# Sparse layer: the key-value latent goes behind the first index scores, GpSimd applies the token factors, VectorE copies the output latents of the last two query tiles

## The chip, the core and the metric

The kernel runs on one core of a Trainium2 chip. The metric is the device time of one execution in microseconds, as the median of several runs. All data is float32, 512 tokens of width 1024.

## What is computed

The reference runs two transformer blocks, one after the other, on the same 512 tokens. The first has two kinds of attention and a mixture of experts; the second has a sparse latent attention (`dsa_mixer`), a feed-forward layer, a second attention (`nsa_mixer`) and another feed-forward layer. The change touches the sparse layer alone. Cut to what matters (`rmsnorm` divides by the root of the mean square over the last axis and multiplies by a gain):

```python
def dsa_mixer(h, rel_bias, w_in, g_q_lat, g_kv_lat, g_k_idx, w_uq, w_q_idx, w_uk, w_uv, w_o):
    c_q, c_kv, k_idx, w_idx = split(h @ w_in)              # widths 256, 128, 64, 8
    c_q, c_kv, k_idx = rmsnorm(c_q, g_q_lat), rmsnorm(c_kv, g_kv_lat), rmsnorm(k_idx, g_k_idx)
    q = einsum('btr,rhd->bthd', c_q, w_uq)                 # 8 heads of 128
    q_abs = einsum('bthd,chd->bthc', q, w_uk) * 128 ** -0.5
    q_idx = einsum('btr,rhd->bthd', c_q, w_q_idx)          # 8 index heads of 64
    def block(qa, qi, wi, t):                              # for each tile of 128 queries
        rel = relu(einsum('bqhd,bsd->bqhs', qi, k_idx))
        score = where(key_pos <= t, einsum('bqh,bqhs->bqs', wi, rel), NEG)
        _, sel = top_k(score, 128)
        c_sel = c_kv[sel]
        logits = einsum('bqhc,bqkc->bqhk', qa, c_sel) + rel_bias[rel_bucket(t - sel)]
        p = masked_softmax(logits, t - sel >= 0)
        return einsum('bqhk,bqkc->bqhc', p, c_sel)
    o = einsum('bthc,chd->bthd', o_lat, w_uv)
    return o @ w_o
```

## The kernel before

The five engines run programs written out by hand, each in its own order, and meet only at semaphores. Results of TensorE go to eight PSUM banks in a fixed rotation: `plan()` gives each group of matmuls a number, the number modulo 8 is its bank, and a group waits until the group eight numbers earlier has been read out (`g_free`). `mm_done` counts finished groups in this order, so an engine that waits for a group also waits for all groups with smaller numbers. `g_read` waits until a group has been read out. SyncE loads weights through a ring of four buffers; a buffer is loaded again when the last group that uses it is done (the second number of a `chunk`). A float32 matmul is two matmul records in the trace.

The normalisation of the sparse layer's latents is postponed. TensorE multiplies the gained but not normalised `x` (`hT`) with `w_in` (`latent`, L1758); ScalarE stores each latent's square (`d_sq`) and the latent times its gain. The sums of squares of `x` and of the four latent blocks come from one group (`stat_rows`, L1791), are turned to columns (`stat_cols`, L1812), and VectorE makes variances and reciprocal roots per token from them (L3101 to L3115, with a root on ScalarE at L2407). A factor per token becomes a row over all partitions by a matmul of ones with a diagonal (`token_row`, L1823). VectorE makes two of the diagonals (L3118) and GpSimd two (L1199). The rows are `k_row` for the index keys, `cq_row`, `ckv_row` and one for `x`.

TensorE's order before: two query latents, index latent, key-value latent, index weights, index queries with `stat_rows` between them, the two column groups, then `index_scores(1)` (L1849), two token rows, `index_scores(2)`, two token rows, `index_scores(3)`. Query tile 0 needs no selection, since it has only 128 keys. In `index_scores(qt)` each of the eight heads has a score matmul of 64 rows (L1244, a helper), which ScalarE reads out through a ReLU (`index_relu`, L2396), and an accumulation with the head's weight on a diagonal (L1846), which waits for that ReLU. The ReLU results lie in six buffers in `hT`.

VectorE then takes the tile's score, times `q_scale` and `k_row` (L3132), and finds the 128 largest in 16 rounds of MAX8 and MATCH_REPLACE8 (`top_rounds`, L3138 and L3139). Tiles 1 and 2 are done in one piece; of tile 3 nine rounds come before the attention, the other seven in every second of its first 14 steps (`last_top`). Between tiles 1 and 2 VectorE multiplies the query latents (L3149) and the key-value latent (L3151) with their token rows. TensorE waits for these three products (`s_dn`, L1858) ahead of the queries `dq`, the turned `ukT`, the absorbed queries `qabs` and the turned latent `ckvtok`.

`dsa_attention` runs 32 items (query tile outermost, then head) in steps. In step s TensorE makes the scores of item s (L1253), turns the probabilities of item s-2 (L1262) and multiplies the values of item s-3 (L1272); VectorE adds the bias and takes the maximum (L2555) and the reciprocal (L2562); ScalarE takes the exponential (L2081), multiplies by the reciprocal (L2087), copies the turned probabilities out (L2095) and then the output latent `o_lat` (L2099; both are `evac`, L2071). From step 19 on VectorE also finishes one block of `x` in each of eight steps (`x_normed`, L3090), and GpSimd adds the selection to the bias (L1209). From step 29 on the output heads (`heads_up`) follow on TensorE and ScalarE, and `heads_low` on VectorE.

Of the kernel before, what the change touches and what calls it, by code (L numbers as in the profile page):

```python
# [6 lines left out]
ALU = mybir.AluOpType  # L7
# [12 lines left out]
H = 8  # L20
# [100 lines left out]
def plan():  # L121
# [150 lines left out]
    group("dlat_kv")  # L272
    group("widx_rows")
    chunk("d_in", 2)
# [5 lines left out]
    index_groups(1)  # L280
    group("token_rows", 2)
    index_groups(2)
# [57 lines left out]
def two_block_kernel(nc, a, out):  # L340

    G, W, W_LAST, W_VALUE = plan()
    with ExitStack() as ctx:
# [159 lines left out]
        s_dvar = sem("latent_variances_ready")  # L503
        s_drcp = sem("latent_rstds_ready")
# [121 lines left out]
        dx_sq = ar(4096, KD, T)  # L626
        stat_sel, stat_fold = sb("stat_columns", [P, KD + 1, 32]), sb("stat_fold", [P, 5])
        d_var, d_rcp, q_scale = sb("latent_variances", [P, 5, NT]), sb("latent_rstds", [P, 5, NT]), sb("index_scale", [P, NT])
# [35 lines left out]
        def index_relu_at(qt, h):  # L664

            return hT[:, 2 + ((qt - 1) * H + h) % 6, 0:(qt + 1) * P]
# [419 lines left out]
        def _(pool):  # L1086
# [105 lines left out]
            for qt in (2, 3):  # L1192
# [3 lines left out]
                if qt == 2:  # L1196
                    pool.wait_ge(s_drcp, 1)
                n, kind = ((2, 4), (3, 0))[qt - 2]
                pool.tensor_tensor(token_diag[n].rearrange("p (t q) -> p t q", t=NT),  # L1199
                                   ident[:, :].unsqueeze(1).broadcast_to([P, NT, P]),  # L1200
                                   d_rcp[:, kind, :].unsqueeze(2).broadcast_to([P, NT, P]), ALU.mult)\
                    .then_inc(s_ddiag_p, 1)
# [29 lines left out]
        def _(pe):  # L1232
# [536 lines left out]
            latent(G["dlat_kv"], 2)  # L1769
# [24 lines left out]
            for j in range(KD):  # L1794
                pe.wait_ge(s_dxsq, j + 1)
                pe.matmul(psum(g)[32 * (j % 4):32 * (j % 4) + 32, :], stat_sel[:, j, :], dx_sq[:, j, :], start=(j < 4),
                          stop=False, skip_group_check=True)
            for n in range(4):
                pe.wait_ge(s_dsq, n + 1)
                last = pe.matmul(psum(g)[32 * n:32 * n + 32, :], stat_sel[:, KD, :], d_sq[:, n, :], start=False,  # L1800
                                 stop=True, skip_group_check=True)
# [13 lines left out]
            for t in range(NT):  # L1815
                last = pe.matmul(psum(g)[:, 5 * t:5 * t + 5], stat_rows[:, t * P:t * P + P], stat_fold[:, :],
# [32 lines left out]
            index_scores(1)  # L1849
            for n in range(2):  # L1850
                pe.wait_ge(s_ddiag, n + 1)
                token_row(G["token_rows"] + n, n)
            index_scores(2)
# [205 lines left out]
        def _(act):  # L2059
# [14 lines left out]
            def dsa_attention(after):  # L2074
                for s in range(DSA_STEPS):
# [20 lines left out]
                    if 0 <= s - 3 < ITEMS:  # L2096
                        h, qt, n = dsa_shape(s - 3)
                        g = G[("dsa", "V", s - 3)]
                        evac(g, o_lat[:, h, qt * P:qt * P + P], psum(g)[:, 0:P])  # L2099
# [288 lines left out]
            latent(G["dlat_kv"], 3, ckv_n[:, 0, :], col("a_g_kv_lat_2"))  # L2388
# [140 lines left out]
        def _(dve):  # L2529
# [11 lines left out]
            def dsa_attention(before, after):  # L2541
                for s in range(DSA_STEPS):
# [15 lines left out]
                    if 0 <= s - 1 < ITEMS:  # L2558
# [3 lines left out]
                        dve.reciprocal(stat[:, i % 3, 2:3], stat[:, i % 3, 1:2]).then_inc(s_rcp, 1)  # L2562
                    after(s)
# [446 lines left out]
            dve.memset(stat_fold[:, 2:5], 0.0)  # L3010
# [6 lines left out]
            dve.tensor_copy(stat_fold[64:96, 3:4], fold4[64:96, 2:3])  # L3017
            dve.tensor_copy(stat_fold[96:128, 4:5], fold4[96:128, 2:3]).then_inc(s_dsel, 1)
# [84 lines left out]
            sums = psum(g)[:, 0:5 * NT].rearrange("p (t k) -> p k t", k=5)  # L3103
# [4 lines left out]
            for kind, n in ((2, QL), (3, P), (4, KVL)):  # L3108
# [3 lines left out]
            g_read(dve, g)  # L3112
            dve.sem_inc(s_dvar, 1)
# [202 lines left out]
```

## Time and profile before

| | us |
|---|---|
| median of 3 runs | 2127.45 (2117.95 to 2132.37) |
| profiled execution, its time | 2125.32 |
| profiled execution, its span | 2123.5 |
| TensorE busy (matmul) | 1987.3 |
| VectorE busy | 959.4 |
| ScalarE busy | 643.1 |
| GpSimd busy | 153.9 |

The span goes from the first to the last instruction of the profiled execution. A busy share is an average over stages with different limits; the sparse layer's index part lies at about 825 to 943 us, its attention at about 943 to 1015 us. The chain of waits is followed back from the last instruction, at each step to what released it.

### The profile page before, as it was taken

Reading aid. Unit: us, or ns where it says so; the run is one execution under the profiler, and the core shown is the slowest. Engines: PE = TensorE matmul, PEld = TensorE weight load, DVE = VectorE, ACT = ScalarE, POOL = GpSimd, SP = SyncE. Lnnn points to the kernel's source line nnn. Section 1 sums busy time; section 2 is a strip of 40 time slices with the busy share of each in tenths; the row PEclk is TensorE's granted clock in tenths of the full one; section 3 lists DMA queues with packets and bytes.
Section 4 is the critical chain, followed back from the end, with each engine's and each line's share of the span. In section 5 each row is a group of like instructions: output and inputs, shape, how many; then the busy total and the mean of one; then the engine's idle time right before and its main releaser. Section 6 shows DMA issues by size and latency. Waiting matters only on the chain.

```text
span 2123.5 us, 23400 instructions
## 1 busy us (share of the span) xinstructions
PE 1987.3 (94%) x8855; PEld 1332.5 (63%) x8855; DVE 959.4 (45%) x1852; ACT 643.1 (30%) x1219; POOL 153.9 (7%) x164
## 2 busy tenths in 40 slices
PE   7989889996999996988999999999799999999998
PEld 3468566573333333445778888865456877888886
DVE  6463635343122122484475455532125756555554
ACT  2662712141111112348432222220025633222222
POOL 1000000021111110104100000020000001000001
PEclk9999999997999997889999999999998999999999
DMA  9505134446999776110222232322421012323211
GB/s 330 189 24 198 41 109 168 160 170 232 417 385 358 276 289 261 40 40 1 80 96 103 81 118 79 119 80 79 165 80 40 1 40 81 118 80 119 79 40 40
DMA packets 103605, 287.06 MB, mean 135 GB/s; under 512 B 13514, under 2 KB 24472, under 8 KB 90448
## 3 DMA queue, kind: packets, MB, share of 16 engines
q1 hardware_dynamic: 92384, 266.60, 33.8%
q0 software_dynamic: 10112, 16.81, 2.3%
q10 hardware_dynamic: 1008, 2.29, 0.3%
q8 instruction: 66, 1.08, 0.2%
q14 instruction: 35, 0.29, 0.0%
HBM read 329.64 MB, written 21.02 MB: 165 GB/s over the span
## 4 chain that ended last, share of the span: by engine, by line
PE 85%; DVE 7%; DMA 3%; ACT 2%; issue 2%; POOL 0%; SPq 0%; ACTq 0%; DVEq 0%; POOLq 0%
PE bank L1327 15%; PE bank L1329 15%; PE bank L1328 15%; PE bank L1244 10%; PE bank L1711 8%; PE bank L1737 4%; PE bank L1286 3%; PE bank L1298 2%; PE bank L1312 2%; PE bank L1762 1%; PE bank L1916 1%; PE bank L1531 1%; PE bank L1695 1%; DVE top L3138 1%; PE bank L1318 1%
## 5 line engine op out<-in xcount | busy, mean ns | idle before, releaser
L1329 PE MATMUL bank<-hidden_high,weights_low 128*128 128x512 f32 x896 | 352.1, 393 | 0.0
L1327 PE MATMUL bank<-hidden_high,weights_high 128*128 128x512 f32 x704 | 277.1, 394 | 11.3 <-DVE weights_low L2615 5.2
L3031 DVE TENSOR_TENSOR weights_low<-weight_ring,weights_high 128x1024 fp32r<-128x1024 f32 x128 | 161.2, 1259 | 269.8 <-ACT weights_high L2163 269.8
L1328 PE MATMUL bank<-hidden_low,weights_high 128*128 128x512 f32 x640 | 249.8, 390 | 0.0
L2163 ACT ACTIVATE weights_high<-weight_ring 128x1024 fp32r<-128x1024 f32 x128 | 135.6, 1060 | 324.3 <-PE bank L1329 324.3
L1327 PE MATMUL bank<-normed_high,weights_high 128*128 128x512 f32 x512 | 201.7, 394 | 3.9 <-DVE weights_low L3031 3.9
L1329 PE MATMUL bank<-normed_high,weights_low 128*128 128x512 f32 x512 | 200.7, 392 | 0.0
L1328 PE MATMUL bank<-normed_low,weights_high 128*128 128x512 f32 x512 | 200.4, 391 | 0.0
L1329 PEld LDWEIGHTS bank<-hidden_high,weights_low 128*128 128x128 f32 x896 | 170.5, 190 | 36.2
L1711 PE MATMUL bank<-weight_ring,arena 128*64 128x512 f32 x464 | 174.6, 607 | 4.8 <-issue 2.9
L1244 PE MATMUL bank<-arena,weight_ring 128*128 128x512 f32 x396 | 173.9, 593 | 0.7 <-DVE hT L3132 0.7
L1327 PEld LDWEIGHTS bank<-hidden_high,weights_high 128*128 128x128 f32 x704 | 133.1, 189 | 41.5 <-DVE weights_low L2615 9.2
L2071 ACT ACTIVATE arena<-bank 128x512 f32<-128x512 f32 (+7 forms) x230 | 103.6, 468 | 145.9 <-PE bank L1244 67.7
L1328 PEld LDWEIGHTS bank<-hidden_low,weights_high 128*128 128x128 f32 x640 | 120.6, 188 | 25.0
L1244 PEld LDWEIGHTS bank<-arena,weight_ring 128*128 128x128 f32 x396 | 74.0, 191 | 92.4 <-issue 90.7
L1327 PEld LDWEIGHTS bank<-normed_high,weights_high 128*128 128x128 f32 x512 | 96.9, 189 | 25.3 <-DVE weights_low L3031 5.0
L1328 PEld LDWEIGHTS bank<-normed_low,weights_high 128*128 128x128 f32 x512 | 97.0, 189 | 20.6 <-issue 0.5
L1329 PEld LDWEIGHTS bank<-normed_high,weights_low 128*128 128x128 f32 x512 | 96.7, 189 | 20.4
L1100 POOL TENSOR_TENSOR chunk_mask<-small,probs_T 128x512 f32<-128x512 f32 x5 | 6.5, 1305 | 1410.0 <-ACT probs_T L2149 1410.0
L2607 DVE TENSOR_TENSOR xT<-bank,xT 128x512 f32<-128x512 f32 x144 | 93.1, 682 | 10.8 <-PE bank L1329 10.8
L2996 DVE SCALAR_TENSOR_TENSOR arena<-bank,slot_weights,arena 128x256 f32<-128x256 f32 x24 | 16.2, 674 | 180.0 <-ACT arena L2359 180.0
L1711 PEld LDWEIGHTS bank<-weight_ring,arena 128*64 128x64 f32 x464 | 52.6, 139 | 65.9 <-issue 65.9
(492 smaller groups left out, 3050.2 us busy)
## 6 DMA issues: line engine op xcount, KB each, us to landing
weight_ring<-in_w_up SPq DMA_DIRECT2D x16, 2048.0 KB, 8.5
weight_ring<-in_w_down SPq DMA_DIRECT2D x16, 2048.0 KB, 7.7
weight_ring<-in_w_gate SPq DMA_DIRECT2D x29, 1024.0 KB
weight_ring<-in_w_up SPq DMA_DIRECT2D x29, 1024.0 KB
weight_ring<-in_w_ada SPq DMA_DIRECT2D x12, 2048.0 KB, 12.8
weight_ring<-in_w_down SPq DMA_DIRECT2D x19, 1024.0 KB
hT<-in_w_down SPq DMA_DIRECT2D x19, 1024.0 KB
weight_ring<-in_w_in SPq DMA_DIRECT2D x7, 2048.0 KB, 14.0
```

The costliest lines, as they stand in the source:

```text
L1244: last = pe.matmul(dst, l, r, start=(n == 0), stop=(n == len(pairs) - 1))
L1286: pe.matmul(psum(g + hd)[:, 0:n], pair_q(kind, p, hd, qt), pair_k(kind, p, hd, n), start=True, stop=True).then_inc(mm_done, 1)
L1298: last = pe.transpose(psum(g)[:, at:at + P], unit_scores(kind, u, hd)[:, kt * P:kt * P + P], ident[:, :])
L1327: pe.matmul(dst, high, rhs_high, start=first, stop=False)
L1328: pe.matmul(dst, high, rhs_low, start=False, stop=False)
L1329: return pe.matmul(dst, low, rhs_high, start=False, stop=last)
L1711: last = pe.matmul(psum(g)[r, :].rearrange("p (g n) -> p g n", g=2), e_tokT[:, b % 2, k, r], weights[side][:, k, :, :], start=(k == 0), st ...
L1737: last = pe.matmul(psum(g)[r, :], e_hidT[:, b % 2, f, r], weights[side][:, f, 512 * n:512 * n + 512], start=(f == 0), stop=(f == 1), skip_ ...
L2071: act.activation(dst, psum(g)[:, :] if src is None else src, func, scale=scale)\
L2163: act.activation(piece_half(w_hi, ch, q), piece_of(ch, q), ACT.Copy).then_inc(s_whi, 1)
L2607: ins = dve.tensor_tensor(xT[:, j, :], psum(g)[:, :], xT[:, j, :], ALU.add)
L3031: dve.tensor_tensor(piece_half(w_lo, ch, q), piece_of(ch, q), piece_half(w_hi, ch, q).bitcast(F32), ALU.subtract).then_inc(s_wlo, 1)
```

## The change

TensorE makes the key-value latent after `index_scores(1)` and ahead of the first token rows, no longer ahead of the index weights. `hT` is still read then, so the ReLU results of tile 1 get a place of their own (`first_relu`). The sum of squares of this latent leaves `stat_rows` and `stat_cols`; it is taken by four matmuls of one column each (`kv_cols`) behind the token rows. VectorE makes the variance from it after four rounds of tile 1, ScalarE takes the root between the copy of `cq_row` and the ReLUs of tile 2, and VectorE takes the reciprocal after eight rounds. GpSimd makes its two diagonals of token factors after both index-weight diagonals, and multiplies the three latents with their token rows in place of VectorE. In the attention, VectorE in place of ScalarE copies `o_lat` out of the bank for query tiles 2 and 3, after the reciprocal.

```diff
@@ plan
-    group("dlat_kv")
     group("widx_rows")
-    chunk("d_in", 2)
...
     index_groups(1)
+    group("dlat_kv")
+    chunk("d_in", 2)
     group("token_rows", 2)
+    group("kv_cols")
     index_groups(2)
@@ buffers; stat_fold, d_var and d_rcp have 4 kinds in place of 5
+        dx_sq, first_relu = ar(4096, KD, T), ar(4096, H, 2 * P)
+        kv_root, eps_kept = sb("key_value_roots", [P, NT]), sb("eps_in_latent_units", [P, NT])
         def index_relu_at(qt, h):
+            if qt == 1:
+                return first_relu[:, h, :]
@@ gpsimd
-                if qt == 2:
-                    pool.wait_ge(s_drcp, 1)
-                n, kind = ((2, 4), (3, 0))[qt - 2]
+            pool.wait_ge(s_drcp, 1)
+            pool.wait_ge(s_krcp, 1)
+            for n, rcp in ((2, kv_root[:, :]), (3, d_rcp[:, 0, :])):
                 pool.tensor_tensor(token_diag[n].rearrange("p (t q) -> p t q", t=NT),
                                    ident[:, :].unsqueeze(1).broadcast_to([P, NT, P]),
-                                   d_rcp[:, kind, :].unsqueeze(2).broadcast_to([P, NT, P]), ALU.mult)\
-                    .then_inc(s_ddiag_p, 1)
+                                   rcp.unsqueeze(2).broadcast_to([P, NT, P]), ALU.mult).then_inc(s_ddiag_p, 1)
+            g_read(pool, G["token_rows"] + 1)
+            for m in range(2):
+                pool.tensor_tensor(cq_n[:, m, :], cq_n[:, m, :], cq_row, ALU.mult).then_inc(s_dn, 1)
+            g_read(pool, G["token_rows_late"])
+            pool.tensor_tensor(ckv_n[:, 0, :], ckv_n[:, 0, :], ckv_row, ALU.mult).then_inc(s_dn, 1)
@@ tensor
-            latent(G["dlat_kv"], 2)
             g = G["widx_rows"]
...
-            for n in range(4):
+            for n in range(3):
                 pe.wait_ge(s_dsq, n + 1)
...
             index_scores(1)
+            latent(G["dlat_kv"], 2)
             for n in range(2):
                 pe.wait_ge(s_ddiag, n + 1)
                 token_row(G["token_rows"] + n, n)
+            g = G["kv_cols"]
+            begin(g)
+            pe.wait_ge(s_dsq, 4)
+            for t in range(NT):
+                last = pe.matmul(psum(g)[:, t:t + 1], d_sq[:, 3, t * P:t * P + P], ones[:, 0:1], start=True, stop=True)
+            last.then_inc(mm_done, 1)
             index_scores(2)
@@ scalar, dsa_attention
-                        evac(g, o_lat[:, h, qt * P:qt * P + P], psum(g)[:, 0:P])
+                        if qt < 2:
+                            evac(g, o_lat[:, h, qt * P:qt * P + P], psum(g)[:, 0:P])
@@ scalar
-            latent(G["dlat_kv"], 3, ckv_n[:, 0, :], col("a_g_kv_lat_2"))
...
             index_relu(1)
             evac(G["token_rows"], k_row)
+            latent(G["dlat_kv"], 3, ckv_n[:, 0, :], col("a_g_kv_lat_2"))
             evac(G["token_rows"] + 1, cq_row)
+            act.wait_ge(s_kvar, 1)
+            act.activation(kv_root[:, :], kv_root[:, :], ACT.Sqrt).then_inc(s_kstd, 1)
             index_relu(2)
@@ vector, dsa_attention, after the reciprocal of item s-1
+                    if 2 * H <= s - 3 < ITEMS:
+                        h, qt, n = dsa_shape(s - 3)
+                        g = G[("dsa", "V", s - 3)]
+                        evac(g, o_lat[:, h, qt * P:qt * P + P], psum(g)[:, 0:P])
@@ vector, variances
-            for kind, n in ((2, QL), (3, P), (4, KVL)):
+            for kind, n in ((2, QL), (3, P)):
...
+            link(dve.tensor_copy(eps_kept[:, :], d_var[:, 1, :]))
             dve.sem_inc(s_dvar, 1)
@@ vector, selection
             g_read(dve, G["token_rows"])
-            top_rounds(1, 0, TOPK // 8)
-            g_read(dve, G["token_rows"] + 1)
-            for m in range(2):
-                dve.tensor_tensor(cq_n[:, m, :], cq_n[:, m, :], cq_row, ALU.mult).then_inc(s_dn, 1)
-            g_read(dve, G["token_rows_late"])
-            dve.tensor_tensor(ckv_n[:, 0, :], ckv_n[:, 0, :], ckv_row, ALU.mult).then_inc(s_dn, 1)
+            top_rounds(1, 0, 4)
+            g = G["kv_cols"]
+            dve.wait_ge(mm_done, done(g))
+            dve.scalar_tensor_tensor(out=kv_root[:, :], in0=psum(g)[:, 0:NT], scalar=1.0 / KVL, in1=eps_kept[:, :],
+                                     op0=ALU.mult, op1=ALU.add).then_inc(freed[g % BANKS], 1)
+            g_read(dve, g)
+            dve.sem_inc(s_kvar, 1)
+            top_rounds(1, 4, 8)
+            dve.wait_ge(s_kstd, 1)
+            dve.reciprocal(kv_root[:, :], kv_root[:, :]).then_inc(s_krcp, 1)
+            top_rounds(1, 8, TOPK // 8)
             top_rounds(2, 0, TOPK // 8)
```

## Rows read from the trace of the kernel before

**Rows 1.** Spans and granted clock of the cores.
```profile
core 0: 2123.5 us, clock 0.965
```
**Rows 2.** Chain of waits, 815 to 950 us: start us, us, what.
```profile
825.64 29.40 PE bank L1762 x64
...
883.62 1.10 PE bank L1825 x2
...
885.45 0.49 DVE arena L3132
...
902.36 1.82 DVE arena L3149 x2
...
905.31 0.54 DVE hT L3132
...
942.88 0.29 DVE scores L2555
```
**Rows 3.** Timeline of TensorE: start, us, engine, line, operation, idle before and its releaser.
```profile
867.52 1.03 PE L1816 MATMUL bank<-stat_fold,arena 128*128 128x5 f32 x8
...
872.65 1.22 PE L1244 MATMUL bank<-arena 64*128 64x256 f32 x2
...
880.70 2.93 PE L1846 MATMUL bank<-hT,scores 128*128 128x256 f32 x6
...
885.50 1.56 PE L1244 MATMUL bank<-arena 64*128 64x384 f32 x6
887.14 0.88 PE L1846 MATMUL bank<-hT,probs 128*128 128x384 f32 x2
...
895.52 2.20 PE L1846 MATMUL bank<-hT,probs 128*128 128x384 f32 x6
...
927.40 1.98 PE L1244 MATMUL bank<-arena,weight_ring 128*128 128x512 f32 x4 [0.70 <-DVE hT L3132]
...
938.87 0.94 PE L1253 MATMUL bank<-arena 128*128 128x128 f32 x6 [0.74 <-ACT arena L2071]
```
**Rows 4.** Stretches: length, busy (instructions) of five engines, granted clock, DMA.
```profile
826.00:832.00 6.00, 6.00 (x11) 2.49 (x10) 3.29 (x5) 6.00 (x11) 0.00 (x0) 0.72 1.01 378
...
866.80:868.50 1.70, 1.70 (x19) 1.68 (x17) 0.64 (x2) 0.60 (x1) 0.39 (x1) 1.00 0.00 0
872.00:880.60 8.60, 8.60 (x16) 3.50 (x14) 4.19 (x4) 2.65 (x5) 4.84 (x3) 0.50 0.00 0
...
884.00:897.50 13.50, 13.41 (x36) 5.27 (x35) 11.22 (x36) 4.90 (x10) 0.00 (x0) 1.00 0.01 1
```
**Rows 5.** Timeline of ScalarE.
```profile
873.30 0.22 ACT L2407 ACTIVATE latent_variances<-latent_variances 128x20 f32<-128x20 f32 x1
...
886.50 1.25 ACT L2071 ACTIVATE hT<-bank 128x384 f32<-128x384 f32 x3 [0.30 <-PE bank L1244]
...
938.84 1.28 ACT L2081 ACT_TABLE_LOAD   x1
```
**Rows 6.** Timeline of VectorE; the second row is the fifth round of tile 1.
```profile
873.55 0.28 DVE L3115 RECIPROCAL latent_rstds<-latent_variances 128x20 f32<-128x20 f32 x1 [3.60 <-ACT latent_variances L2407]
...
890.23 0.43 DVE L3138 MAX8 top<-arena 128x8 f32<-128x256 f32 x1
```
**Rows 7.** Groups by line and form, 942 to 1015: busy us, mean ns, idle before.
```profile
L2071 ACT ACTIVATE arena<-bank 128x128 f32<-128x128 f32 x32 | 8.5, 266 | 0.2 <-PE bank L1272 0.2
...
L1209 POOL TENSOR_TENSOR small<-toeplitz_bias,arena 128x512 f32<-128x512 f32 x4 | 6.0, 1509 | 1.7 <-DVE stat L2555 1.6
```
**Rows 8.** VectorE's copy line L2539: duration in ns min/median/max, forms.
```profile
L2539 DVE COPY arena<-bank x5: 291/692/693, 91.4 to 472.4; 128x512 f32<-128x512 f32 x4, 128x128 f32<-128x128 f32 x1
```
**Rows 9.** Timeline of all engines in two of the attention's steps.
```profile
976.57 0.73 DVE L3090 SCALAR_TENSOR_TENSOR xT<-xT,g_first,rstd 128x512 f32<-128x512 f32 x1
...
976.70 0.91 PE L1272 MATMUL bank<-probs_T,arena 128*128 128x128 f32 x6
...
978.29 0.56 DVE L2555 CUSTOM_DVE_ANT_0 scores<-bank,rtmp 128x384 f32<-128x384 f32 x1 [0.98 <-PE bank L1253]
```

More of the change, by code:

```diff
@@ L503, in two_block_kernel @@
         s_dvar = sem("latent_variances_ready")
+        s_kvar = sem("key_value_variance_ready")
+        s_kstd = sem("key_value_std_ready")
+        s_krcp = sem("key_value_rstd_ready")
         s_drcp = sem("latent_rstds_ready")
@@ L625, in two_block_kernel @@
         k_row, cq_row, ckv_row = sbuf_p[:, 2, :], ar(2048, T), ar(2560, T)
-        dx_sq = ar(4096, KD, T)
-        stat_sel, stat_fold = sb("stat_columns", [P, KD + 1, 32]), sb("stat_fold", [P, 5])
-        d_var, d_rcp, q_scale = sb("latent_variances", [P, 5, NT]), sb("latent_rstds", [P, 5, NT]), sb("index_scale", [P, NT])
+        dx_sq, first_relu = ar(4096, KD, T), ar(4096, H, 2 * P)
+        kv_root, eps_kept = sb("key_value_roots", [P, NT]), sb("eps_in_latent_units", [P, NT])
+        stat_sel, stat_fold = sb("stat_columns", [P, KD + 1, 32]), sb("stat_fold", [P, 4])
+        d_var, d_rcp, q_scale = sb("latent_variances", [P, 4, NT]), sb("latent_rstds", [P, 4, NT]), sb("index_scale", [P, NT])
         o_cmp = hT
@@ L1796, in _ @@
                 pe.matmul(psum(g)[32 * (j % 4):32 * (j % 4) + 32, :], stat_sel[:, j, :], dx_sq[:, j, :], start=(j < 4),
-                          stop=False, skip_group_check=True)
-            for n in range(4):
+                          stop=(j == KD - 1), skip_group_check=True)
+            for n in range(3):
                 pe.wait_ge(s_dsq, n + 1)
@@ L1815, in _ @@
             for t in range(NT):
-                last = pe.matmul(psum(g)[:, 5 * t:5 * t + 5], stat_rows[:, t * P:t * P + P], stat_fold[:, :],
+                last = pe.matmul(psum(g)[:, 4 * t:4 * t + 4], stat_rows[:, t * P:t * P + P], stat_fold[:, :],
                                  start=True, stop=True)
@@ L3009, in _ @@
             moe_schedule(turn_tokens, gate_up, turn_hidden, down)
-            dve.memset(stat_fold[:, 2:5], 0.0)
+            dve.memset(stat_fold[:, 2:4], 0.0)
             dve.tensor_copy(stat_fold[:, 0:2], fold4[:, 0:2])
@@ L3016, in _ @@
             dve.tensor_copy(stat_fold[0:64, 2:3], fold4[0:64, 2:3])
-            dve.tensor_copy(stat_fold[64:96, 3:4], fold4[64:96, 2:3])
-            dve.tensor_copy(stat_fold[96:128, 4:5], fold4[96:128, 2:3]).then_inc(s_dsel, 1)
+            dve.tensor_copy(stat_fold[64:96, 3:4], fold4[64:96, 2:3]).then_inc(s_dsel, 1)
             for t in range(NT):
@@ L3102, in _ @@
             dve.wait_ge(mm_done, done(g))
-            sums = psum(g)[:, 0:5 * NT].rearrange("p (t k) -> p k t", k=5)
+            sums = psum(g)[:, 0:4 * NT].rearrange("p (t k) -> p k t", k=4)
             dve.tensor_scalar(d_var[:, 0, :], sums[:, 0, :], 1.0 / D, EPS, ALU.mult, ALU.add)
```

## The prediction

> **What bounds the kernel now.** The sum is made against the profiled execution: its span is 2123.5 us [rows 1], its time 2125.32 us (1.8 us lie around the span), and the median of the three runs is 2127.45 us, 2.1 us above it. After the span I read the chain of waits over the sparse layer's index part [rows 2]. TensorE sets the time through the four latents and the first index scores, those of query tile 1, until the first token row (L1825) at 883.62. ScalarE copies that row out as `k_row`, and from 885.45 to 942.88 the chain is VectorE alone: the top-128 rounds of tiles 1, 2 and 3, with the three token-factor products between 902.36 and 905.31. So whatever the other engines do between 885 and 943 is free as long as it arrives in time.
>
> How much room they have is the next thing to read. TensorE starts its first attention score at 938.87 [rows 3], and ScalarE's load of the exponential's table runs from 938.84 for 1.28 us, to 940.1 [rows 5]. VectorE's first score ends at 942.88 + 0.29 = 943.17. The TensorE and ScalarE path is thus 3.1 us early. TensorE also waits 0.70 us at 927.40 for a bank that VectorE frees when it begins tile 3 [rows 3]; a later TensorE would not wait there. Its room is about 3.1 + 0.7 = 3.8 us.
>
> The last view is the granted clock [rows 4]. After the tiny matmuls of the index weights and statistics (866.8 to 868.5) and the start of the first index scores, the clock fell to 0.50, the 1.2 GHz level, and stayed there from 872 to 880.6 with TensorE busy 8.60 of 8.60 us. The second index scores, tile 2, ran at 1.00, or 2.4 GHz, with no gap before them.
>
> **The change part by part.** *The moved latent.* It takes 16 of the 64 records of L1762 (29.40 us, 7.35 for one latent) from in front of the first index scores and puts them between these and the token rows. VectorE's first round needs `k_row`, the first token row still stands behind both, and the end at 883.62 does not move: 0. What can move it is the clock in which the latent runs. If it inherits the half clock for as long as the stretch at the head of the latents shows (0.72 mean over 6 us, so 3.4 us at half [rows 4]), it loses 1.7 us; one record pair fewer in the statistics gives back some 0.2. I take -0.2, between -0.2 and +1.5. The index weights' load buffer is held until this latent is done, so SyncE's load of the second output-projection piece starts later, by about the move itself, and its user stands behind the whole attention: 0.
>
> *VectorE's chain.* It loses 905.31 - 902.36 = 2.95 us of products [rows 2]. It gains a small product from a bank and a reciprocal of 4 columns, at most 0.28 each by the nearest row [rows 6]; their waits are over by then (the columns are made on TensorE some 3 us earlier, the root lies four rounds back). Net -2.4.
>
> *GpSimd.* It now waits for the new reciprocal (after round 8, about 894.8) and then makes two diagonals and three products. At up to 1.51 each [rows 7] the first four end by 901, and the last follows the late token row. TensorE asks for the diagonals after the second index scores and for the products before L1862, at 914.5 before: hidden, 0. Without that cover it would cost up to 5 x 1.51 us.
>
> *The new wait on ScalarE.* This is the step that costs. Behind the `cq_row` copy ScalarE now waits for `s_kvar`, which VectorE raises only after four rounds, and then takes a root; queued behind are the eight ReLUs of tile 2, and TensorE's accumulations (L1846) wait for these. Before, the fifth round began at 890.23 [rows 6]. With 0.28 for the new product and 0.22 for the root [rows 5] the ReLUs start at 890.75 instead of 886.50: 4.25 us late. On TensorE, the new column sums cost about 1 us (eight records, as L1816 [rows 3]) and lie in this wait. The first accumulation comes at about 891.3 instead of 887.14, 4.2 later, after some 3 us without work. That alone is just over the room of 3.8.
>
> *The clock behind that wait.* TensorE does in that stretch what it did before the fall of the clock (tiny matmuls, then 64-row index matmuls, L1244 at 885.50 [rows 3]) and then also stands still. So I expect the clock at half when the second index scores go on, and, since the first ones did not win it back while TensorE was fully busy [rows 4], at half to about their end. The price of one of the 20 alternating records: at full clock (895.52 - 887.14)/20 = 0.42 [rows 3]; at half it lies between 0.575, the first scores' (880.70 - 872.65)/14 with 256 columns in place of 384, and 0.84, twice 0.42. I take 0.80, near the doubling, as both rows stream without a gap: 20 x 0.38 = +7.6. The last six records took 2.20 at full clock, and 2.93 at half for 256 columns, so about 4.4 for 384: 0 to +2.2, by where the clock returns; I take half, +1.1.
>
> The second index scores then end 4.2 + 7.6 + 1.1 = 12.9 us later. The rest of TensorE's path follows at the pace of before, less the wait of 0.70: +12.2. The table load ends at 938.84 + 12.2 + 1.28 = 952.3, and the first exponential starts there instead of at 943.17: +9.1. VectorE's own path is not the bound: its tile 2 starts at 897.7 + 12.9 = 910.6 instead of 905.31, and 37.6 us later it is at 948.2.
>
> *The copies of the output latents.* ScalarE loses 16 copies of 0.27 [rows 7], and VectorE gains 16 of 0.29 (a 128x128 copy out of a bank took 291 ns [rows 8]). In the attention's steps at three tiles' width VectorE waits for TensorE's score, so ScalarE is not what it waits for, and a copy must find a hole. TensorE's values end at 976.70 + 0.91 = 977.61; copy (0.29) and `x_normed` (0.73) come to 978.63, but the next score began at 978.29 [rows 9]: +0.34, in about every second of the four or five steps that have all three, so +0.7. At the end, where the output heads queue on ScalarE, two or three copies less give -0.4. Net +0.3; the bounds are -4.3 (all 16 off the path) and +4.7 (all 16 on it).
>
> Sum: -0.2 + 9.1 + 0.3 = +9.2 us.
>
> **One rule beside this.** The row is the 8.60 busy microseconds at clock 0.50 [rows 4]. The Trainium skill (TensorE: Matmul & The Clock Gate, "What's actually happening") says that the throttled clock is the default and activity releases it. By that a busy TensorE would have the full clock back early in the second index scores, and the sum would be about +2; this trace's first index scores speak against it.
>
> **The rivals.** *The clock returns early* (beside it stands the rule just named): half speed for 3.4 us only, as at the head of the latents. 3.4 x (1 - 0.42/0.80) = 1.6 on top of 4.2 - 0.7 gives a table load that ends at 945.2, +2.0, and +2.1 in all: 2127 to 2130. For it, a short stretch stands in rows 4; against it, the long one is in the same kind of work.
>
> *The clock holds.* Then 4.2 - 0.7 = 3.5: the table is loaded at 943.6, +0.4, in all +0.5: 2126 to 2128. Against it: the 3 us gap and what precedes it.
>
> *Faster: VectorE's chain sets the start after all.* If the ReLUs are late by no more than 3.8 - 2.4 = 1.4 us, VectorE's 2.4 us arrive whole, and if ScalarE bounds the attention its 4.3 us come on top: -2.4 to -6.7, 2119 to 2125. For it speak the 37.6 us of VectorE alone in rows 2. Against it, the wait sits behind four rounds, which makes 4.25 and not 1.4; it decides from there.
>
> *Worse: every copy lies on VectorE's path, or the moved latent runs at half clock*: +4.7 or +1.7 on top of the forecast, +11 to +14: 2136 to 2141.
>
> **How the numbers follow.** Forecast 0.58, early return 0.16, clock holds 0.12, faster 0.08, worse 0.06. On the profiled time the forecast gives 2125.3 + 9.2 = 2134.5, on the median 2136.7; I say 2136. Its own range is 2131 to 2142 (+7 to +11, on either base). Rivals of both signs hold 0.42, so the range reaches down over the two clock cases and a part of the faster one, and up over the worse one, with the scatter of the runs shown (-9.5 to +4.9 around the median): 2122 to 2146. One per cent is 21 us, about what a measurement of this kernel tells from no change. Faster by that would need 2106, below every case: 0.01. Slower by it needs 2149, beyond the worse case by a disturbed run: 0.05. Within 1%: 0.94.
>
> **What would show it.** Right: the first VectorE round starts within 1.5 us of 885.45; ScalarE idles some 4 us before tile 2's first ReLU, released by the root's wait; granted clock 0.50 over most of the second index scores; VectorE's tile 2 and its first attention score wait for TensorE; the first score some 9 us later, and the attention as long as before within 2 us. Wrong: a clock of 1.00 there (then the clock step falls and about +1 to +2 is left), an earlier `k_row`, or an attention shorter by over 2 us (then ScalarE was its bound).

## The result, and the profile after

The changed kernel takes 2137.31 us (median of 8 runs) against 2125.27 us before (8 runs). The record's ratio over all these runs is 1.0046, with a 95% interval of 1.0032 to 1.0060, or +9.8 us (6.8 to 12.8). It is not the quotient of the two medians, which lie 12.0 us apart (the two means lie 9.6 apart); the text goes by the ratio. The kernel is slower, by less than 1%. The forecast was 2136 us, or +9.2.

One of the eight runs took 2125.66 us at a mean granted clock of 0.965, the value of [rows 1]; the other seven have 0.959 to 0.963. No trace of that run is kept, so where its clock held is not shown.

The profiled execution took 2132.41 us. Its span and clock stand in the line below; the span is 6.8 us longer than in [rows 1].

```profile
core 0: 2130.3 us, clock 0.963
```

The sparse layer's latents start at 821.88 here and at 825.64 in [rows 2]. Nothing of the change lies ahead of that point, and in the profiled executions of the table below it lies between 821.78 and 830.97; so stages are compared from there. The difference of 6.8 is then -3.76 ahead of the latents, +0.48 from there to VectorE's first round, +9.57 from that to the first exponential, +0.72 in the attention and -0.21 behind it.

TensorE after, its timeline (columns as in [rows 3]):

```profile
882.70 1.02 PE L1868 MATMUL bank<-ones,arena 128*128 128x1 f32 x8 [0.41 <-ACT arena L2400]
883.65 1.55 PE L1255 MATMUL bank<-arena 64*128 64x384 f32 x6
887.93 1.62 PE L1856 MATMUL bank<-hT,probs 128*128 128x384 f32 x2 [2.73 <-ACT hT L2088]
...
903.67 4.21 PE L1856 MATMUL bank<-hT,probs 128*128 128x384 f32 x6
...
948.24 0.94 PE L1264 MATMUL bank<-arena 128*128 128x128 f32 x6 [0.74 <-ACT arena L2088]
```

A pair of accumulation records took 0.88 in [rows 3] and takes 1.62 here; the last six took 2.20 and take 4.21. Ahead of the first pair TensorE stands idle for 2.73 us, until ScalarE's ReLU releases it. Why the ReLU is late stands on ScalarE's timeline:

```profile
887.20 0.20 ACT L2433 ACTIVATE key_value_roots<-key_value_roots 128x4 f32<-128x4 f32 x1 [3.58 <-DVEq L3176]
887.32 1.23 ACT L2088 ACTIVATE hT<-bank 128x384 f32<-128x384 f32 x3
...
948.21 1.28 ACT L2098 ACT_TABLE_LOAD   x1
949.50 0.40 ACT L2098 ACTIVATE probs<-scores,stat 128x128 f32<-128x128 f32 x1
```

The root idles ScalarE for 3.58 us, and the releaser is VectorE's queue, at the variance behind four rounds. The last row is the first exponential. In the kernel before it waited for VectorE's score, and here it follows the table load at once:

```profile
943.21 0.40 ACT L2081 ACTIVATE probs<-scores,stat 128x128 f32<-128x128 f32 x1 [3.09 <-DVE stat L2555]
```

The granted clock, in stretches of the first and the second index scores and of the third ones (columns as in [rows 4]):

```profile
860.50:874.00 13.50, 13.50 (x26) 6.59 (x26) 1.99 (x5) 3.42 (x7) 2.20 (x2) 0.50 0.00 0
...
890.00:900.00 10.00, 10.00 (x14) 3.00 (x12) 8.77 (x30) 1.47 (x3) 4.48 (x4) 0.50 0.00 0
912.00:926.00 14.00, 14.00 (x29) 4.48 (x28) 13.21 (x36) 3.49 (x7) 0.28 (x1) 1.00 0.00 1
```

The second index scores run at 0.50 with TensorE busy 10.00 of 10.00 us; in [rows 4] they had 1.00. VectorE's first round (the first row below) waits in both kernels. Behind it VectorE now waits for TensorE at two places where it was the chain itself in [rows 2]:

```profile
882.17 0.48 DVE L3156 SCALAR_TENSOR_TENSOR arena<-bank,index_scale,probs 128x256 f32<-128x256 f32 x1 [17.30 <-ACT probs L2088]
...
907.99 0.62 DVE L3156 SCALAR_TENSOR_TENSOR hT<-bank,index_scale,probs 128x384 f32<-128x384 f32 x1 [8.56 <-PE bank L1856]
...
948.88 0.29 DVE L2575 CUSTOM_DVE_ANT_0 scores<-bank,toeplitz_bias 128x128 f32<-128x128 f32 x1 [3.26 <-PE bank L1264]
```

Tile 2 waits 8.56 us for its scores, and the first attention score waits 3.26.

### The profile page after: what moved, and what is told of

Same layout as the page of the kernel before. It is cut to its first block, busy times and chain, and to the rows that moved or that the text cites. A ratio compares the mean times of both kernels' runs of the same rounds, so it can differ in the third digit from the quotient of the medians.

```text
span 2130.3 us, 23421 instructions
## 1 busy us (share of the span) xinstructions
PE 1992.4 (94%) x8861; PEld 1333.6 (63%) x8861; DVE 961.1 (45%) x1866; ACT 640.8 (30%) x1204; POOL 152.4 (7%) x167
## 4 chain that ended last, share of the span: by engine, by line
PE 87%; DVE 5%; DMA 3%; ACT 2%; issue 2%; POOL 0%; SPq 0%; ACTq 0%; DVEq 0%; POOLq 0%
PE bank L1338 15%; PE bank L1340 15%; PE bank L1339 15%; PE bank L1255 12%; PE bank L1722 8%; PE bank L1748 4%; PE bank L1297 3%; PE bank L1309 2%; PE bank L1323 2%; PE bank L1773 1%; PE bank L1856 1%; PE bank L1933 1%; PE bank L1542 1%; PE bank L1706 1%; DMA weight_ring<-in_w_ada 1%
## 5 line engine op out<-in xcount | busy, mean ns | idle before, releaser
L1338 PE MATMUL bank<-hidden_high,weights_high 128*128 128x512 f32 x704 | 277.5, 394 | 12.6 <-DVE weights_low L2639 6.4
L1338 PE MATMUL bank<-normed_high,weights_high 128*128 128x512 f32 x512 | 201.6, 394 | 3.9 <-DVE weights_low L3054 3.9
L1338 PEld LDWEIGHTS bank<-hidden_high,weights_high 128*128 128x128 f32 x704 | 133.6, 190 | 43.1 <-DVE weights_low L2639 10.5
L1338 PEld LDWEIGHTS bank<-normed_high,weights_high 128*128 128x128 f32 x512 | 96.9, 189 | 25.4 <-DVE weights_low L3054 5.2
L2205 ACT ACTIVATE hidden_high<-scores 128x512 fp32r<-128x512 f32 x64 | 40.5, 633 | 172.0 <-DVE scores L3101 172.0
## 6 DMA issues: line engine op xcount, KB each, us to landing
weight_ring<-in_w_ada SPq DMA_DIRECT2D x12, 2048.0 KB, 12.9
```

Of the source, the lines that this page charges most:

```text
L1338: pe.matmul(dst, high, rhs_high, start=first, stop=False)
```

## The experiments

The theory: ScalarE's wait empties TensorE ahead of the second index scores, the clock falls there and stays down, and TensorE's path becomes the bound. The rivals: the moved latent, or VectorE's copies, make the loss; or the wait makes it without the clock. The kernels stand in one table. Except for the second runs of two of them (e11 and e12), each was run 6 to 12 times. "Change" is the ratio to the kernel before on the same chip, less one, times 2126 us, with its 95% interval (run beside the experiments, the kernel before has medians of 2126.55 to 2127.02). The other columns come from one profiled execution each: the time from the latents' start to the first exponential, the time from the first exponential to the first matmul of L1338 (L1327 in the kernel before, the one that follows the output heads), and the granted clock over most of the first and second index scores.

| kernel | median us | change us | to first exponential | attention | clock, first / second scores |
|---|---|---|---|---|---|
| before | | | 117.57 | 73.75 | 0.50 / 1.00 |
| after | 2137.31 | +9.8 (6.8 to 12.8) | 127.62 | 74.47 | 0.50 / 0.50 |
| e1_root_late | 2124.73 | -2.6 (-5.7 to +0.4) | 116.64 | 74.62 | 1.00 / 0.50 |
| e11, the same again | 2126.32, one run | | 115.04 | 74.10 | 0.50 / 1.00 |
| e2_wait_alone | 2137.34 | +9.6 (6.4 to 12.5) | 126.87 | 72.94 | 0.50 / 0.50 |
| e3_copies_back | 2135.88 | +8.3 (5.5 to 11.3) | 126.85 | 72.87 | 0.50 / 0.50 |
| e4_fill | 2127.53 | +1.1 (-0.6 to +3.0) | 117.61 | 75.04 | 0.50 / 1.00 |
| e5_latent_back | 2135.46 | +9.6 (5.7 to 13.4) | 127.05 | 74.37 | 0.50 / 0.50 |
| e6_pool_products | 2124.02 | -2.8 (-5.3 to -0.4) | 114.71 | 72.77 | 0.50 / 1.00 |
| e7, root late, copies back | 2122.22 | -4.9 (-7.4 to -2.3) | 115.39 | 72.68 | 0.50 / 1.00 |
| e8_two_fills | 2121.50 | -5.3 (-7.7 to -3.0) | 113.41 | 73.06 | 1.00 / 1.00 |
| e9_one_fill_each | 2118.09 | -6.2 (-9.8 to -2.6) | 109.71 | 73.04 | 1.00 / 1.00 |
| e10_fill_first | 2117.72 | -8.7 (-11.9 to -5.5) | 109.66 | 72.96 | 1.00 / 1.00 |
| e12, the same again | 2120.26, one run | | 109.61 | 72.95 | 1.00 / 1.00 |

**The wait alone, put into the kernel before.**

```diff
             evac(G["token_rows"] + 1, cq_row)
+            act.wait_ge(s_four, 1)
             index_relu(2)
@@ vector engine
-            top_rounds(1, 0, TOPK // 8)
+            top_rounds(1, 0, 4)
+            dve.sem_inc(s_four, 1)
+            top_rounds(1, 4, TOPK // 8)
```

> The kernel before with one thing added: VectorE signals after four rounds of tile 1, and ScalarE waits for that signal ahead of tile 2's ReLUs. No latent is moved, no product, no copy. Theory: ReLUs about 4 us late, TensorE idle about 3 to 4 us ahead of the first L1846 accumulation, granted clock 0.50 over the second index scores, the first attention score about 9 us late: +8 to +11 us. Rival (moved latent or copies make the loss): 0. Rival (the wait alone, clock stays at 1.00): the room of 3.8 us takes nearly all of it, +0.5.

TensorE's timeline:

```profile
890.82 1.55 PE L1245 MATMUL bank<-arena 64*128 64x384 f32 x6
896.23 1.62 PE L1847 MATMUL bank<-hT,probs 128*128 128x384 f32 x2 [3.86 <-ACT hT L2072]
```

and a stretch of the second index scores:

```profile
898.00:915.00 17.00, 17.00 (x23) 6.09 (x24) 10.89 (x33) 2.45 (x5) 2.36 (x2) 0.50 0.00 0
```

One wait, with no other edit, gives +9.6 us, the whole size of the change's loss. There are no column sums in this kernel, so the half clock doesn't need them.

**The latent back in its old place.** On TensorE, ScalarE and in the plan, `dlat_kv` goes back ahead of `widx_rows`; all else is as after.

> The kernel after with the key-value latent back ahead of the index weights, on TensorE, on ScalarE and in the load plan. Theory (ScalarE's wait and the clock behind it make the loss): the loss stays, +8 to +10 us against the kernel before, with half clock over the second index scores. Rival (the moved latent makes the loss, by what it does to the clock or to the first token row): 0 to +2.

TensorE's timeline, the first accumulation of tile 2:

```profile
887.34 1.62 PE L1857 MATMUL bank<-hT,probs 128*128 128x384 f32 x2 [3.38 <-ACT hT L2088]
```

The gap, the price of a pair and the loss (+9.6) stay. The moved latent is not the cause.

**The root later.** The wait and the root leave the place ahead of tile 2's ReLUs and go behind four of them:

```diff
                         act.activation(d_var[:, :, :], d_var[:, :, :], ACT.Sqrt).then_inc(s_dstd, 1)
+                    if qt == 2 and h == 4:
+                        act.wait_ge(s_kvar, 1)
+                        act.activation(kv_root[:, :], kv_root[:, :], ACT.Sqrt).then_inc(s_kstd, 1)
...
-            act.wait_ge(s_kvar, 1)
-            act.activation(kv_root[:, :], kv_root[:, :], ACT.Sqrt).then_inc(s_kstd, 1)
             index_relu(2)
```

> The kernel after, but ScalarE takes its wait for the key-value variance, and the root, only ahead of the fifth ReLU of tile 2 instead of ahead of the first. Theory (the wait ahead of the ReLUs empties TensorE, the clock falls to half, the second index scores run at half): no idle TensorE ahead of the first L1856 accumulation, granted clock 1.00 over the second index scores, VectorE's chain sets the first attention score again. That is -2.4 us for the shorter VectorE chain and +1 for the attention, so between -3 and 0 us against the kernel before. Rivals: if the moved latent makes the loss, or VectorE's copies of the output latents do, the loss of the changed kernel stays, +9 us. If the clock falls whatever ScalarE does (the latent and the column sums leave TensorE in the state in which it falls), half clock over the second scores without the gap: about +4 to +6.

The time is as the theory has it, and the loss is gone; the profile is not. TensorE has no gap, and still these are the stretches of the first and of the second index scores:

```profile
861.00:867.00 6.00, 6.00 (x20) 2.99 (x21) 2.20 (x5) 3.24 (x7) 2.41 (x2) 1.00 0.00 0
882.00:899.00 17.00, 17.00 (x24) 6.18 (x23) 10.97 (x38) 2.55 (x6) 4.49 (x4) 0.50 0.00 0
```

With the first ones at full clock VectorE's first round came 51.80 us behind the latents' start, against 59.81 before, and the second ones took nearly all of it away again. So a gap is not the only thing that brings the clock down. Two of the twelve runs took 2114.64 and 2116.76 us at a mean clock of 0.969, the highest of the twelve; they have no trace. Whether the fall over the second scores belongs to this kernel, a second profile tells.

> A second profile of the kernel with the late root alone, whose first profile showed 1.00 over the first index scores and 0.50 over the second with no gap ahead of them. If that belongs to the kernel: the same again. If a short lean stretch brings the clock down in some executions and not in others: half clock over the first and 1.00 over the second, as with the late root and the copies back on ScalarE, or 1.00 over both (about 2115 us). Half over both, as with the wait, is expected by neither.

The same two stretches in it:

```profile
866.00:877.00 11.00, 11.00 (x21) 5.43 (x21) 1.62 (x4) 3.42 (x7) 1.25 (x1) 0.50 0.00 0
890.00:899.00 9.00, 9.00 (x23) 3.29 (x23) 8.25 (x29) 2.96 (x8) 2.97 (x3) 1.00 0.27 100
```

In this execution of the same program it is the other way round, as in the kernel before. In both executions the fall comes behind a short lean stretch (tiny matmuls, then 64-row ones), once at the first place and once at the second. Of all the profiles, none without the gap shows half clock over both.

**Work in the gap.** ScalarE's wait stays as after, and TensorE gets three more 128x512 matmuls, whose results are overwritten:

```diff
             g = G["kv_cols"]
             begin(g)
+            for _ in range(3):
+                pe.matmul(psum(g)[:, :], ones[:, :], token_diag[0], start=True, stop=True)
```

> The kernel after with three more 128x512 matmuls (1536 columns, results overwritten) ahead of the statistic's column sums, so that TensorE has work in a part of the time in which ScalarE waits. ScalarE's wait is left as it is. If the gap on TensorE is what brings the clock down: granted clock at or near 1.00 over the second index scores, and only the 4 us of wait against 3.8 us of room are left: 0 to +2 us against the kernel before. If the clock falls for what TensorE did before the gap (columns of one element, 64-row matmuls) or from the wait's length alone: half clock as in the changed kernel, +9 us or a little more. If the wait alone is the cost, without the clock: +9, though the clock reads 1.00.

TensorE's timeline:

```profile
887.25 2.74 PE L1867 MATMUL bank<-arena,ones 128*128 128x512 f32 x6
...
893.05 0.88 PE L1856 MATMUL bank<-hT,probs 128*128 128x384 f32 x2 [0.80 <-ACT hT L2090]
```

and the stretch over the second index scores:

```profile
893.00:903.00 10.00, 9.95 (x25) 4.00 (x26) 9.31 (x32) 3.12 (x7) 4.49 (x4) 1.00 0.00 1
```

TensorE does 2.74 us more work in the same place, and the kernel is some 9 us faster than after. ScalarE's wait ends as late as after: the first accumulation comes 5.76 us behind VectorE's first round in both (893.05 - 887.29, 887.93 - 882.17). A pair takes 0.88 again. The first round and the first exponential of this kernel:

```profile
887.29 0.48 DVE L3158 SCALAR_TENSOR_TENSOR arena<-bank,index_scale,probs 128x256 f32<-128x256 f32 x1 [17.16 <-ACT probs L2090]
...
945.07 0.40 ACT L2100 ACTIVATE probs<-scores,stat 128x128 f32<-128x128 f32 x1
```

The first exponential comes 57.78 us behind the first round, against 57.76 before. The loss is therefore the clock's, and the wait by itself costs nothing against the kernel before. It only takes away what VectorE's shorter chain would have gained. This is the forecast's rival "the clock holds", brought about by the edit.

**The copies back on ScalarE.**

```diff
                         g = G[("dsa", "V", s - 3)]
-                        if qt < 2:
-                            evac(g, o_lat[:, h, qt * P:qt * P + P], psum(g)[:, 0:P])
+                        evac(g, o_lat[:, h, qt * P:qt * P + P], psum(g)[:, 0:P])
...
-                    if 2 * H <= s - 3 < ITEMS:
-                        h, qt, n = dsa_shape(s - 3)
-                        g = G[("dsa", "V", s - 3)]
-                        evac(g, o_lat[:, h, qt * P:qt * P + P], psum(g)[:, 0:P])
```

> The kernel after with all copies of the output latents back on ScalarE. Theory: the copies cost about 1 us in the attention and nothing ahead of it, so this kernel is +7.5 to +9 us against the kernel before, its first attention score as late as in the changed kernel, and the stretch from the first score to the first output-head matmul 74.1 us as before instead of 75.1. Rival (the copies make the whole loss): 0.

The attention is 1.60 us shorter than after (72.87 against 74.47), the rest as slow. By time the two kernels differ by 1.5 us, with intervals that overlap. The place shows in the groups by line and form over the attention, first after, then with the copies back (busy us, mean ns, idle before):

```profile
L3113 DVE SCALAR_TENSOR_TENSOR xT<-xT,g_first,rstd 128x512 f32<-128x512 f32 x8 | 8.9, 1119 | 0.0
...
L1220 POOL TENSOR_TENSOR small<-toeplitz_bias,arena 128x512 f32<-128x512 f32 x4 | 5.1, 1272 | 4.0 <-DVE stat L2575 4.0
```

```profile
L3108 DVE SCALAR_TENSOR_TENSOR xT<-xT,g_first,rstd 128x512 f32<-128x512 f32 x8 | 5.9, 738 | 0.0
...
L1220 POOL TENSOR_TENSOR small<-toeplitz_bias,arena 128x512 f32<-128x512 f32 x4 | 6.1, 1516 | 1.7 <-DVE stat L2574 1.6
```

`x_normed` takes 1119 ns in place of 738, and GpSimd's bias addition is the faster for it. One step of each, all engines, after and then with the copies back:

```profile
989.91 1.27 POOL L1220 TENSOR_TENSOR rtmp<-toeplitz_bias,arena 128x512 f32<-128x512 f32 x1 [1.24 <-DVE stat L2575]
990.03 0.29 DVE L2559 COPY arena<-bank 128x128 f32<-128x128 f32 x1
990.24 1.49 DVE L3113 SCALAR_TENSOR_TENSOR xT<-xT,g_first,rstd 128x512 f32<-128x512 f32 x1
```

```profile
994.29 0.73 DVE L3108 SCALAR_TENSOR_TENSOR xT<-xT,g_first,rstd 128x512 f32<-128x512 f32 x1
...
994.38 1.78 POOL L1220 TENSOR_TENSOR rtmp<-toeplitz_bias,arena 128x512 f32<-128x512 f32 x1 [0.81 <-DVE stat L2574]
```

With the copy ahead of it, `x_normed` starts 0.33 us behind GpSimd's addition and ends 0.55 us behind its end, so it is the one that is stretched (six of the eight steps go this way). Without the copy it starts 0.09 us ahead, and GpSimd's is stretched to 1.78.

**The products on GpSimd, alone.** In the kernel before, the three products of L3149 and L3151 are moved to GpSimd, and nothing else.

> The kernel before with one thing changed: the three token-factor products are made on GpSimd and not on VectorE. No wait on ScalarE, no moved latent, no copies. Theory: VectorE's rounds alone set the time between the first token row and the first attention score, so its 2.95 us of products come off whole: -2.5 to -3 us, with the first score about 3 us earlier counted from VectorE's first round. Rival (TensorE's path is as long already): 0 to -0.5.

VectorE's timeline, its first round and its first attention score:

```profile
887.91 0.48 DVE L3137 SCALAR_TENSOR_TENSOR arena<-bank,index_scale,probs 128x256 f32<-128x256 f32 x1 [7.42 <-ACT probs L2076]
...
942.49 0.29 DVE L2560 CUSTOM_DVE_ANT_0 scores<-bank,toeplitz_bias 128x128 f32<-128x128 f32 x1
```

From VectorE's first round to its first score it is 54.58 us, against 57.43 in [rows 2]. That is -2.85 of the 2.95, and by time it is -2.8 (-5.3 to -0.4). This part of the change is a gain when it stands alone.

**Both suspects undone.** The late root and the copies on ScalarE in one kernel.

> The kernel after with both suspects undone: ScalarE's wait and root only ahead of the fifth ReLU of tile 2, and all output-latent copies on ScalarE. It is also a second look at TensorE without a gap ahead of the second index scores, after the earlier kernel with the late root showed half clock there with no gap. If the fall needs the gap and that look was an exception: clock 1.00 over the second index scores. If the column sums and the 64-row matmuls bring it down by themselves when the first index scores ran at full clock: half clock again in one of the two index scores, never in both. By time: the late root alone measured -2.5 us, the copies alone 1.4 us, so -3 to -4.5 us against the kernel before.

The stretches of the first and second index scores:

```profile
862.00:873.00 11.00, 11.00 (x21) 5.43 (x21) 1.62 (x4) 3.12 (x7) 0.98 (x1) 0.50 0.00 0
886.00:896.00 10.00, 10.00 (x27) 3.93 (x26) 9.15 (x32) 2.72 (x7) 4.21 (x4) 1.00 0.21 79
```

At -4.9 us it is faster than the kernel before, a little better than expected. What is left of the fall is over the first index scores (the first of the two stretches), where the kernel before has it too.

**Dense work ahead of the first index scores.** On top of the last kernel, dense matmuls go between `widx` and `stat_cols`, in two of the three kernels also ahead of `kv_cols`: three and three, one and one, one and none. The diff is that of the first.

```diff
             g = G["stat_cols"]
             begin(g)
             g_read(pe, G["stat_rows"])
+            for _ in range(3):
+                pe.matmul(psum(g)[:, :], ones[:, :], stat_rows[:, :], start=True, stop=True)
```

> The kernel with the late root and the copies on ScalarE, and three dense 128x512 matmuls with overwritten results ahead of each of the two sets of tiny column matmuls (the statistic's columns ahead of the first index scores, the key-value column sums ahead of the second). Theory (lean work on TensorE brings the clock down, dense work between keeps it): clock 1.00 over both index scores; the first ones 5 us shorter, less 0.65 for each fill, so about -7 to -9 us against the kernel before. If fills don't hold the clock ahead of the first index scores: half clock there and -2 to -3 us.

TensorE's timeline ahead of the first index scores:

```profile
862.82 2.82 PE L1826 MATMUL bank<-arena,ones 128*128 128x512 f32 x6
865.48 0.95 PE L1828 MATMUL bank<-stat_fold,arena 128*128 128x4 f32 x8
```

The clock held in both places, but at -5.3 us the gain is smaller than the 7 to 9 expected. The expectation had the price of a fill wrong by a factor of four: three matmuls are six records and took 2.82 us, not 0.65, which is half of the 5.9 us that they gave (first index scores 8.90 us long, 14.79 after).

> The kernel with the late root, the copies on ScalarE, and one dense 128x512 matmul in place of three ahead of each set of tiny column matmuls. Three of them took 2.7 to 2.8 us (two records each), so one is about 0.94. Theory (dense work between the lean stretches keeps the clock): clock 1.00 over both index scores, and 1.8 us less on TensorE's path at the first place, up to 1.8 at the second: -7 to -9 us against the kernel before. Rival (one is too little): half clock over one of the two index scores, -3 to -5 us, as without a fill.

One matmul in each place holds the clock as well. Its first exponential comes 3.70 us earlier than with three, which is about two matmuls of 0.94 us fewer in each of the two places, on the path.

> As the last, but with the one dense matmul ahead of the statistic's columns only, none ahead of the key-value column sums. If a fall left out ahead of the first index scores comes in the second ones instead, as in the kernel with the late root alone: clock 1.00 over the first, 0.50 over the second, TensorE's path sets the first attention score, about -3 to -5 us against the kernel before. If each place stands for itself: 1.00 over both, -8 to -10 us.

The stretches of the first and second index scores, in the first of its two profiles:

```profile
867.00:874.00 7.00, 7.00 (x25) 3.81 (x25) 1.62 (x4) 3.31 (x7) 1.76 (x1) 1.00 0.00 0
886.00:896.00 10.00, 10.00 (x26) 3.89 (x27) 9.16 (x32) 3.04 (x8) 3.90 (x4) 1.00 0.25 93
```

> A second profile of the kernel with one dense matmul ahead of the statistic's columns. If the fill holds the clock over the first index scores: 1.00 there again, and 1.00 or 0.50 over the second, 2113 to 2121 us. If the first look was chance: half clock over the first index scores.

Both profiles show 1.00 over both index scores, 109.66 and 109.61 us to the first exponential. At -8.7 us (-11.9 to -5.5) the version with the root late, the copies on ScalarE and one matmul ahead of `stat_cols` beats the kernel before and the changed one. Between it and the version with a second matmul these runs show no difference: their intervals overlap.

## Why the prediction was right, step by step

*The wait.* The prediction had tile 2's ReLUs 4.25 us late, TensorE idle for some 3 us and the first accumulation 4.2 late. Counted from VectorE's first round, the first ReLU moved by 4.1 (from 1.05 to 5.15) and the first accumulation by 4.07 (from 1.69 to 5.76), with 2.73 idle. The kernel with this wait alone has the whole loss.

*The clock.* The prediction had half clock over the second index scores to about their end, at 0.80 a record. The runs show 0.50, and 1.58 a pair or 0.79 a record. The last six records took 4.21 against 2.20, which is +2.0 where +1.1 was taken as the middle of 0 to 2.2: the half clock held to the very end. Counted from the first round, the second index scores end 13.4 later; 12.9 was foretold. One part of the reasoning was too broad: the tiny and 64-row matmuls were named together with the gap as what brings the clock down. The tiny column sums are not needed, since the wait alone has none. The 64-row matmuls stand ahead of the gap in every kernel, so no run shows the gap without them. And lean work without the gap is not enough: two of the three profiles with the root late and no fill have full clock there.

*Early return, the rival with 0.16.* It needed a clock that comes back while TensorE is busy. The row is 10.00 of 10.00 us busy at 0.50. The Trainium skill (TensorE: Matmul & The Clock Gate, "What's actually happening") has activity release the throttle; this trace doesn't agree for this kind of work: TensorE was busy without a gap from 887.93 to the end of the scores and stayed at half.

*The clock holds, the rival with 0.12.* It foretold +0.5. The fill made this case: the first exponential moved by +0.02 against the kernel before, and the time by +1.1 (-0.6 to +3.0). The prediction's room of 3.8 us on TensorE's path was therefore about right: a delay of 4.07 was just absorbed.

*VectorE's chain, -2.4, hidden.* With the root late and the clock as before (e11), these are the first round and the first exponential:

```profile
886.68 0.48 DVE L3157 SCALAR_TENSOR_TENSOR arena<-bank,index_scale,probs 128x256 f32<-128x256 f32 x1 [16.88 <-ACT probs L2088]
...
941.95 0.40 ACT L2098 ACTIVATE probs<-scores,stat 128x128 f32<-128x128 f32 x1
```

They lie 55.27 us apart, against 57.76 before: -2.49. That is the gain that the change would have kept. With ScalarE's wait in place VectorE waits for TensorE, and the gain is lost.

*The moved latent, -0.2 (to +1.5).* The first round came at +0.48 from the latents' start, at -0.07 with the copies back and at -0.02 with the latent back in its old place. That is nothing, within what one execution can tell. The sign "within 1.5 us of 885.45" holds in this form only: the row says 882.17, because this execution was 3.76 us earlier ahead of the latents.

*GpSimd's work, 0.* Its last product:

```profile
909.63 1.27 POOL L1213 TENSOR_TENSOR arena<-arena 128x512 f32<-128x512 f32 x1 [13.63 <-ACT arena L2088]
```

It ended at 910.90, well ahead of TensorE's first use of the products behind the third index scores, at 924.86. It is hidden, as foretold.

*The copies, +0.3 (-4.3 to +4.7).* This is the mis-sized term. The step gave `x_normed` its 0.73 us and let the copy find a hole; `x_normed` measured 1.12 on average, because the copy pushed it behind the start of GpSimd's addition. The five profiles with these copies on VectorE have 74.10 to 75.04 us in the table's attention column, the eight experiments with the copies on ScalarE 72.68 to 73.06: +1.6 between the means (74.52 and 72.91). The 75.04 is that of e4, whose clock was at half from 948 to 957; without it the mean is 74.39, and the difference +1.5. Against the profiled kernel before it reads +0.72 alone, and that one execution ran the attention's start at half clock for about twice as long as after. Its stretch:

```profile
943.00:955.00 12.00, 8.62 (x33) 7.25 (x33) 8.67 (x38) 7.97 (x35) 0.31 (x1) 0.50 0.01 2
```

After shows 0.50 there from 953 to 959 and 1.00 from 960 on.

*The sum.* The first exponential was foretold at +9.1 from the first round and came at +9.57; the whole was foretold at +9.2 and measured +9.8. The wait was 0.1 smaller than foretold and the twenty records 0.2 smaller (+7.4), the last six records were 0.9 larger and the copies 1.2 larger. The stages (9.57 and 1.5) would add up to some 11, and the interval of 6.8 to 12.8 holds that too, so the run times do not tell how exact the total is. That 2137.31 lies so near 2136 is partly luck: the forecast started from 2127.45, the median of three runs, and the eight runs have 2125.27, on which its +9.2 gives 2134.5.

## What to carry to other kernels

A wait on an engine that feeds TensorE can cost more than its length when it empties TensorE: here 3.58 us of ScalarE's idle time cost some 9 us, through the clock of the 20 us behind them (+9.8 with the fall, +1.1 without it). Before a wait is put ahead of a queue of ReLUs, look whether it can stand some instructions later; four ReLUs further back it left no gap on TensorE, and the loss was gone. Where TensorE must pass through lean work ahead of a long stretch of small matmuls, dense work among it can hold the clock: here one dense matmul of 0.94 us brought the first exponential 5.7 us forward (115.39 to 109.66). And work that moves to another engine is priced with its neighbours, not with its own duration alone: a copy of 0.29 us changed which of `x_normed` and GpSimd's addition started first, and the second one was stretched.

## What the runs showed of the hardware

The alternating 64-row and 128-row matmuls of the second index scores kept the clock that they had behind their first accumulation pair. In all 14 profiles the first six 64-row records ran at full clock (1.55 or 1.56 us). From the second pair to the end it was 0.50 in five and 1.00 in nine, with TensorE busy all but without a gap in both. In four of the five the clock had fallen by the end of a gap of 2.72 to 3.86 us, in the fifth (the late root's first profile) during the first pair, without a gap. In the five, it came back as the scores ended: the four records of the token rows behind them took 1.89 to 2.46 us, against 1.88 at full clock.

The same program met the fall in different places: half clock over the first index scores in one execution, over the second in another. With the fill ahead of `stat_cols` all four profiles show 1.00 over the first ones; without it, nine of ten show half clock there.

`x_normed`, with two operands in SBUF, and GpSimd's addition stretch each other by order of start: in the two steps shown, 0.73 and 1.78 us when VectorE's is first, 1.49 and 1.27 when GpSimd's is. The Trainium skill (SBUF — State Buffer, "Who interferes with whom") says that such a VectorE instruction contends with a GpSimd one that reads SBUF, and that the order of issue decides which blocks; these rows agree, by the order of start. The runs show the order and the times, not the cause of it.
